# The pooled unit's operands in another buffer, two slot pairs open longer, and four-block weight transfers from block 168

## What was changed

It has three parts.

1. `d` and `dT` move from `work` to `own`, the buffer of the input that ga, gb and the pooling have read by then. So pair 9 opens again at count 136 and not at 148.
2. Pair 8 stays open up to block 162 (`RESIDUAL_FROM`). `h` and the final gain are loaded at count 162 and not at 148. For the blocks 154 to 161 all ten pairs are in use, 20 slots.
3. From block 168 to 447 the pairs 0 and 1, the pairs 2 and 3, and the pairs 6 and 7 are no longer given out alone: each of these three places takes four blocks in one transfer of 4 MB, with 32 KB a row, which waits until both pairs are free. Pairs 4, 5 and 9 still take two blocks. There are 51 such transfers, and 181 transfers in all instead of 232.

```diff
+RESIDUAL_FROM = place("out0", 0, 22)
+FOURS = ((0, 1), (2, 3), (PAIRS + 1, PAIRS + 2))
+FOURS_FROM = end("out0", 0) - 4
+FOURS_TO = CHUNKS - 12
...
-        [(end("kv", 0), end("pool", 0))],
-        [(end("kv", 0), POOL_FROM), (end("pool", 0), end("gc", 0))]]
+        [(end("kv", 0), RESIDUAL_FROM)],
+        [(end("kv", 0), POOL_FROM), (end("u", 0), end("gc", 0))]]
...
-        pair = min(open_, key=lambda p: (open_[p], p))
-        pairs = (pair,)
+        units = [(p,) for p in open_]
+        if FOURS_FROM <= c < FOURS_TO:
+            units = [u for u in units if not any(u[0] in f for f in FOURS)] + [f for f in FOURS]
+        pairs = min(units, key=lambda u: (max(open_[p] for p in u), u))
...
+        d = own_store[:, 0:GROUPS * STRIP].rearrange("p (g c) -> p g c", g=GROUPS)
+        dT = own_store[:, GROUPS * STRIP:2 * GROUPS * STRIP].rearrange("p (g b c) -> p g b c", g=GROUPS, b=4)
...
-        d = work(GROUPS * STRIP).rearrange("p (g c) -> p g c", g=GROUPS)
-        dT = work(GROUPS * STRIP).rearrange("p (g b c) -> p g b c", g=GROUPS, b=4)
...
-                act.wait_ge(chunks_used, end("pool", 0))
+                act.wait_ge(chunks_used, RESIDUAL_FROM)
```

## The program it belongs to

```
    for layer in range(DEPTH):
        hn = rms_norm(h, norm_g[layer])
...
            q, k, v, gate_a, u_b, gate_b = jnp.split(z, AB_SPLITS, axis=-1)
            y_a = window_attention(q, k, v, rel_bias, attn_sinks[i]) * jax.nn.silu(gate_a)
            y_b = multiscale_pool(u_b, w_pool[i], pool_scale[i]) * jax.nn.silu(gate_b)
            h = h + jnp.concatenate([y_a, y_b], axis=-1) @ w_out_ab[i]
...
            val, glu_gate, gate_c = jnp.split(z, 3, axis=-1)
            y_c = conformer_conv(val, glu_gate, dw_w[i], dw_b[i], ln_g[i], ln_b[i]) * jax.nn.silu(gate_c)
            h = h + y_c @ w_out_c[i]
    return rms_norm(h, final_norm_g)[:, N_META:]
```

## The kernel as it stood

| | |
|---|---|
| Time before, median of 3 runs | 1209.2 us (1207.27 to 1210.88) |
| Time of the profiled execution | 1207.95 us |
| Its span on the slowest core (core 6) | 1206.1 us |
| Spans of cores 0, 2, 4 | 1204.8, 1204.8, 1204.9 us |
| TensorE busy (share of the span) | 1144.9 us (95%) |
| VectorE, ScalarE busy | 309.5, 73.7 us |
| Weight stream | 232 transfers, 95.6% of the DMA engines' time |
| Mean DMA rate over the span | 410 GB/s |

### Its profile

How to read it: one execution, slowest core, us unless ns; L and a number is a source line. 1 busy time by engine, 2 the same in 40 slices (tenths; PEclk the granted TensorE clock), 3 DMA queues, 4 the chain that set the end, 5 groups by cost and what they waited for, 6 DMA issues and landing times.

```text
span 1206.1 us, 22570 instructions; the slowest of 8 cores (1167.6 to 1206.1 us)
## 1 busy us (share of the span) xinstructions
PE 1144.9 (95%) x10790; PEld 403.8 (33%) x10790; DVE 309.5 (26%) x345; ACT 73.7 (6%) x155; POOL 12.4 (1%) x9
## 2 busy tenths in 40 slices
PE   6999999999999999999999999999999998877775
PEld 3544534334444433333333333333333332211211
DVE  2112301112346210100100008509239069400000
ACT  1000111121000000000101000000000001100000
POOL 0003000000000000000000000000000000000000
PEclk9999999999999999999999999999999999999999
DMA  8999899997999989999999999999999999999994
GB/s 364 425 425 425 347 429 426 398 420 288 418 427 425 404 328 426 429 426 426 427 427 425 427 427 427 426 429 426 425 428 426 427 428 428 425 428 428 427 428 196
DMA packets 36380, 494.16 MB, mean 410 GB/s; under 512 B 4160, under 2 KB 4416, under 8 KB 6208
## 3 DMA queue, kind: packets, MB, share of 16 engines
q1 hardware_dynamic: 34992, 486.29, 95.6%
q10 hardware_dynamic: 1296, 6.43, 1.3%
HBM read 491.66 MB, written 1.05 MB: 409 GB/s over the span
## 4 chain that ended last, share of the span: by engine, by line
PE 83%; DMA 16%; SPq 0%; ACT 0%; DVE 0%; issue 0%; ACTq 0%
PE ps L402 77%; DMA raw<-w_stream 16%; PE ps L436 4%; PE ps L509 1%; PE ps L471 0%; PE ps L455 0%; PE ps L481 0%; PE ps L496 0%; PE ps L497 0%; PE ps L482 0%; SPq L341 0%; ACT attn L987 0%; SPq L345 0%; ACT attn L993 0%; SPq L354 0%
## 5 line engine op out<-in xcount | busy, mean ns | idle before, releaser
L402 PE MATMUL ps<-raw,own 128*32 128x512 f32 x3488 | 382.7, 593 | 2.6 <-DMA raw<-w_stream 2.6
L402 PE MATMUL ps<-raw,work 128*32 128x512 f32 x1888 | 212.4, 600 | 32.5 <-DMA raw<-w_stream 32.5
L402 PEld LDWEIGHTS ps<-raw,own 128*32 128x32 f32 x3488 | 117.4, 110 | 252.0 <-issue 245.7
L402 PEld LDWEIGHTS ps<-raw,work 128*32 128x32 f32 x1888 | 67.5, 111 | 169.7 <-issue 129.8
L402 PE MATMUL ps<-attn,own 128*32 128x512 f32 x1072 | 119.8, 593 | 2.1 <-DMA attn<-w_stream 2.1
L402 PE MATMUL ps<-work,own 128*32 128x512 f32 x1072 | 119.8, 593 | 0.0
L402 PE MATMUL ps<-raw,attn 128*32 128x512 f32 x816 | 89.0, 592 | 0.0
L800 DVE TENSOR_TENSOR work<-attn,cols 128x1984 f32<-128x1984 f32 x32 | 71.2, 2226 | 1.1
L803 DVE TENSOR_REDUCE attn<-work 128x64 f32<-128x1984 f32 x32 | 71.0, 2220 | 1.1
L402 PEld LDWEIGHTS ps<-work,own 128*32 128x32 f32 x1072 | 38.0, 110 | 72.3 <-issue 72.2
L402 PEld LDWEIGHTS ps<-attn,own 128*32 128x32 f32 x1072 | 34.7, 110 | 82.2 <-issue 78.3
(11 more groups left out here) (130 smaller groups left out, 387.9 us busy)
## 6 DMA issues: line engine op xcount, KB each, us to landing
raw<-w_stream SPq DMA_DIRECT2D x146, 2048.0 KB, 22.0
attn<-w_stream SPq DMA_DIRECT2D x44, 2048.0 KB, 25.4
work<-w_stream SPq DMA_DIRECT2D x38, 2048.0 KB, 17.7
work<-x_t SPq DMA_DIRECT2D x7, 416.0 KB, 18.2
raw<-w_stream SPq DMA_DIRECT2D x2, 1024.0 KB, 6.5
attn<-w_stream SPq DMA_DIRECT2D x2, 1024.0 KB, 33.9
attn<-bias_in ACTq DMA_DIRECT2D x1, 1664.0 KB, 22.3
work<-rows_in ACTq DMA_DIRECT2D x1, 1536.0 KB, 13.5
```

What stands on the lines that cost most here:

```text
L402: mm = nc.tensor.matmul(ps[TG * s:TG * s + TG, bank + i, :], stationary(j, s, g), block_of(c, STRIP * s, STRIP), start=j == 0 and onto is ...
```

## On the chip

Run time stayed within half a per cent, down by 0.21%.

The changed kernel takes 1206.37 us (median of 9 runs, 1204.98 to 1208.26) against 1209.11 us of before (9 runs): a ratio of 0.9979 (95% interval 0.997 to 0.9988), 2.7 us faster. The forecast was 1206.0 us, 3.1 us faster. A second measurement, 11 runs on another occasion, gave 0.998 (0.9971 to 0.9989).

What follows compares the result with a forecast made beforehand. The DMA stream's last landing, fixed by when its queue was last dry, bounds the kernel. Start +0.3 and records -3.4 sum to -3.1 us, from 1209.2 to 1206.0 us rounded; range 1201.0 to 1210.5.

Steps and rivals of the forecast that it cites:

- The bound: From 466 us the DMA queue never rests; the end is set by the last landing, TensorE's losses in between hidden.
- The first two parts put the stream ahead, the third takes it back: Before block 178: 13 us ahead from hole and residual, then lost waiting for count 166; net -0.3 us on the stream's start.
- The forecast of this term: Start of the unbroken stream: -0.3 us on core 6, about +0.9 on other workers; taken as +0.3 us.
- The forecast gap: Ahead of block 178's landing, ending near 495 us: some 6.5 us of idle queue.
- The rate: Fours in or behind block 178: 9 fewer records each at 7.5 ns, 50 fours, -3.4 us.
- the second row's 0.87 MB and 9.5%: One of two profile rows solved for record cost: 0.87 MB and 149 records in 16 x 22 us; gave 7.5 ns.
- The row of the queue that starts from empty: Stretch from 446 us, used instead in solving for record cost: 35 ns a record, -15.8 us; not taken.
- Rival B: Packets don't get longer than 16 KB: +0.3 - 0.4, so 1209 us; chance 0.25.
- The forecast of 429 GB/s: Where fours run, the stream goes at 429 GB/s instead of 427.
- Does the queue run dry again: Blocks 214 and 218 just hold (582.8 against 583.4, 593.1 against 593.1 us); from block 248 the margin is 20 us, shrinking to 5.
- The wait at block 236: Near 646 us, start of vg: TensorE waits 3 us for the four; cost 0, regained behind 1000 us.
- rival D: Low clock behind TensorE's waits in fours; up to 2.2 us lost per four hidden, two dips each give 1215 us; chance 0.06.

Runs made afterwards that it cites:

- Part 3 alone: Fours from block 168 on, with the pairs and residual as in the kernel before: 1210.51 us, ratio 1.0011 against before.
- own semaphores: Changed kernel with each four issued as two 2 MB transfers, TensorE waiting for each half on its own semaphore: 1209.13 us, ratio 0.9998 against before.
- the other pairs of kernels: Parts 1 and 2 without fours against with fours from 236: 1203.88, 1201.69 us; part 1 without fours against with them: 1205.73, 1201.91 us.
- the second experiment: Changed kernel with each four issued as two 2 MB transfers, 16 KB a row, behind one wait: 1209.11 us, ratio 1.0001 against before.

## Afterwards

### Why the prediction was right, and where it was off

**The bound.** That the last landing sets the end, while TensorE is busy 95% of the span, held in every kernel but the one with the four at block 452. Three of them moved the place where the queue is dry last and are told from before by it: 4 to 5 us faster without the fours, 7.2 faster with the fours from 236, 4.3 slower with the fours from 188. Part 3 alone went the expected way too, but within its interval.

**The first two parts put the stream ahead, the third takes it back.** Shown: alone the first two are worth 4 to 5 us, and with the plan's fours in packets of 16 KB nothing is left of it (1209.11 against 1208.86, and 1209.13 against 1209.09 with own semaphores). The forecast of this term was +0.3 us; measured by these times 0.0 to 0.3. The single numbers behind it were less good. The forecast gap was 6.5 us; the share from 478 to 500 us is 0.80, so 4.4 us are idle. Block 181 landed at 507.8 us in this execution, not 505.1: all counts of core 6 came 1.4 us later (494.37 against 492.97 for count 166), and a 4 MB transfer into the empty queue took 13.4 us, where the forecast had 7.2 + 4.9 = 12.1. By this landing the four workers are 1.7, 1.9, 2.4 and 4.1 us behind those of before, though their spans are shorter, so it is a rough measure of the term, and that +0.3 came out so well is partly luck.

The 1.4 us have a cause that the prediction had no place for. In this execution the workers 0 and 6 run 1.8 and 1.4 us behind from their first blocks on, the other two don't. The rows of core 6 for TensorE's second group of instructions, before and after:

```profile
17.66 5.36 PE L402 MATMUL ps<-raw,work 128*32 128x512 f32 x48 [1.29 <-DMA raw<-w_stream]
...
17.41 7.05 PE L414 MATMUL ps<-raw,work 128*32 128x512 f32 x48 [2.41 <-DMA raw<-w_stream]
```

The same 48 instructions take 1.7 us more; the granted clock from 17.4 to 24.4 us is 0.76, where it was 1.00. TensorE sets the pace up to the last dry moment, so such a loss at the start stays in the stream.

**The rate.** Forecast -3.4 us, measured -2.7 (6 ns a record instead of 7.5); the other pairs of kernels, with 40 fours, give 2.2 us (6 ns) and 3.8 us (11 ns), and the packets' own time 9 ns. So the size is right within what these times can tell. That it is, is partly luck: the second row's 0.87 MB and 9.5% are rounded, and the rounding alone lets the solution be anything from 3 to 12 ns. The row of the queue that starts from empty, 35 ns, was the wrong one to go by. Rival B, packets that stay at 16 KB, is out by the packet count, and the second experiment shows what it would have given. The forecast of 429 GB/s held behind 1000 us and before 900. In between it did not (changed kernel, core 6):

```profile
800.00:900.00 100.00, 100.00 (x940) 36.70 (x936) 40.65 (x27) 2.40 (x6) 0.00 (x0) 1.00 1.00 429
900.00:1000.00 100.00, 100.00 (x940) 36.70 (x936) 56.94 (x36) 1.20 (x3) 0.00 (x0) 1.00 1.00 423
```

From 950 to 960 us the share is 0.96, at 390 GB/s, so some engines had idle moments there. I take it for the engines that are ahead of the others, for which the 12 blocks of distance were too short in late vg; that is not shown. The end didn't suffer. The share from 1182 to 1190 us is 0.85 instead of 0.53: eight engines have their last packet end at 1182.2 to 1183.4 us before and at 1187.6 to 1188.0 now, the other eight, which set the last landing, at 1191.6 to 1194.6 before and at 1191.8 to 1192.8 now.

**Does the queue run dry again.** At the place of the least margin, blocks 214 and 218, the share stays at 0.99 (changed kernel, core 6). There is no second gap.

```profile
585.00:596.00 11.00, 11.00 (x108) 3.38 (x104) 3.78 (x7) 2.85 (x7) 0.00 (x0) 1.00 0.99 404
```

**TensorE.** The wait at block 236 came (2.7 us, forecast 3), and it is hidden, as the kernel with own semaphores shows. The low clock (rival D) came as well, 0.92 over 176 us, but not once per four. Core 6 has five slow stretches there, each 1.7 to 2.8 us longer than the same instructions take otherwise, 10 us in all, for 13 fours. Two of its rows:

```profile
1056.02 10.51 PE L414 MATMUL ps<-raw,work 128*32 128x512 f32 x96 [2.38 <-DMA raw<-w_stream]
...
1075.73 8.91 PE L414 MATMUL ps<-raw,work 128*32 128x512 f32 x64 [5.77 <-DMA raw<-w_stream]
```

The first is at full speed (110 ns an instruction), the second took 1.8 us more than the 7.07 us of 64 instructions elsewhere. One stretch lost 2.8 us, more than the 2.2 us up to which rival D called it harmless in every four, but most fours lost nothing, and TensorE still idles 27 of the 176 us. The Trainium skill (TensorE: Matmul & The Clock Gate, "HAM oscillation") names the pattern, bursts that begin at the low clock behind waits for DMA. This trace agrees in part: four bursts behind such waits, of 2.64 to 5.77 us, were slow, and the one behind 2.38 us was not; the fifth slow stretch follows a wait of 2.25 us for VectorE. They are free here because a four's work leaves room, as the kernel with own semaphores shows.

**What was not asked.** The prediction took the third part's loss of the lead as given. It is not in the fours but in where they begin. At block 178 the queue has no work ahead when the four's place comes free; begun at vg, behind gc 0, in which TensorE goes faster than the stream, the fours find it full. The time from issue to landing shows this reserve in the kernel before: 17.6 us for block 180 and 24.6 us for block 238, where 7.2 us is an empty queue. Begun there they keep the lead.

### What to carry to other kernels

When a stream runs at the DMA engines' full rate to the end, look for the last moment at which its queue was dry, however early that is and however busy the compute engine is: in this kernel idling before it was free, and idling at it was the kernel's. Larger transfers lengthen the distance between a slot's release and its next load; begin them where the queue has the most work ahead, end them before the last few blocks, and expect from the larger packets only some ns each. Of two edits in one change, time each alone: here one gave 4 to 5 us, and the other took it back and gave 2.7.

### What the runs showed of the hardware

- A packet of 32 KB instead of two of 16 KB saves 6 to 11 ns by the times (2.7 us over 450 records on each engine; 2.2 and 3.8 us over 360) and 9 ns by the packets' own time. In a stream that never pauses, 2 MB transfers run at 427 GB/s and a mix with 4 MB at 429.
- An issue into an empty queue lands 7.2 us later for 2 MB and 13.4 us later for 4 MB; in the full queue 2 MB take 4.9 us each.
- TensorE's granted clock fell in some bursts behind idle times of 2.2 to 6.1 us: 0.92 in the mean over 176 us with fours, 0.99 with the same transfers waited for by halves. Behind 6.1 us of idling 64 instructions took 9.49 us instead of 7.04; behind 2.41 us 48 took 7.05 instead of 5.36; behind 2.38 us 96 took their usual 10.51.
- The 16 DMA engines don't end together: at the end of a stream that never pauses eight of them are done 8 to 12 us before the others, a share of 0.53 from 1182 to 1190 us. The refills of instructions (queue q8) take 0.5% of 16 engines' 1206 us, 96 us; if they fall on eight engines alone, that is 12 us for each, an estimate that agrees with the lag.
